# Hybrid attention, convolution and experts block: modulation rows spread by DMA, norm scale and shift applied behind a router with stationary weights

## The chip, the cores and the metric

One Trainium2 (trn2) chip, one core. The metric is device microseconds of one execution of the whole program; the kernel before ran three times, with a median of 1962.36 us (1960.22 to 1965.06).

## What is computed

One transformer block on 256 tokens of 2048 features, all in float32. Cut to what matters here:

```python
mod = (silu(c) @ w_ada + b_ada)[:, None, :]
sh1, sc1, g1, sh2, sc2, g2 = split(mod, 6)
h = rmsnorm(x, g_norm_mix) * (1 + sc1) + sh1
x = x + g1 * hybrid_mixer(h)           # attention over 64 chosen keys, short convolution, gates, @ w_o
h = rmsnorm(x, g_norm_ffn) * (1 + sc2) + sh2
g_logits = h @ w_rg + b_rg             # 4 groups
e_logits = h @ w_re + b_re             # 32 experts, the best 2 of the best group are taken
x = x + g2 * sum_of_chosen_experts(h)  # silu(h @ w_gate) * (h @ w_up) @ w_down, 512 wide
out = rmsnorm(x, g_norm_final)
```

## The kernel before

The program is written engine by engine: each engine has its own instruction stream, in the order of the text, and they meet in semaphores. A table, PLAN, holds for every stage how often each bank of PSUM and each weight slot is used; `filled` and `emptied` wait on a bank's counter, `claim` (on SP) waits for a weight slot. SP issues nearly all loads, in one order. Six slots of 2 MB (w0 to w5) hold the weights. The 256 tokens are two halves of 128.

The stages in order: modulation rows for the first norm, norm, keys and values, index scores and top-k, attention with convolution ("main"), the gates with the merge ("gate", 8 turns), the output projection ("out", 4 turns of two units of 256 columns), the second norm, the router, the route (choice of experts, ranks, a plan of tiles), and 32 expert tiles of 64 tokens. The other four modulation rows (g1, sh2, sc2, g2) are made beside "main", "gate" and "out" and kept in `modrow`, at partitions 0, 32, 64 and 96.

What the change touches:
- `spread_rows` (L1000 to L1005, called at L1010 and L1049) takes one partition of `modrow` to all 128 by a matmul with an identity column (L1004); ACT copies the four banks out (L653, L686). This is done three times ahead of "out" (g1, sh2, sc2) and once behind it (g2).
- Ahead of "out", ACT makes the high half of the merged activations (L646) and of the first weights (L641), DVE their low half (L1428) and PoolE that of the weights (L461). PE waits for all of DVE's before its first matmul of a unit, L1022, the modulation row of that unit; then come L1033 to L1035, three products for each chunk of 128.
- In "out", DVE multiplies each unit by g1 (L1440) and adds it to the residual (L1444), ACT sums the squares (L670). A ones-matmul (L1044, L1046) turns the partial sums of the modulation row, and DVE adds it to `modrow` (L1448).
- The second norm: DVE finishes the root (L1210 to L1216, with ACT's square root, L681), then writes h = x * root * gain (L1476) and adds the shift (L1478), in four pieces; PE transposes (L779), ACT copies (L691).
- The router (L1061) has the activations stationary and 36 columns moving; DVE adds the bias (L1494) and runs the route in a chain of dependent small operations, up to L1591. With the ranks it makes the mask of tile 0 (L1485).
- Each expert tile: PE gathers tokens by a mask (L1079), ACT copies them (L710), PE transposes (L1088), ACT copies the turned tokens (L715), PE runs gate and up (L1127), combines the tile before (L1102), runs down in two halves (L1113), and in between makes the gathered tokens of the next tile. DVE scales the down result (L1660) and adds combined rows to the residual (L1640).
- SP loads the first expert's weights only after the spread of g2 (L372).

## Time and profile before

| what | value |
|---|---|
| median of three executions | 1962.36 us |
| profiled execution, its own time | 1960.53 us |
| span of the profile | 1958.8 us |
| mean granted clock of TensorE | 0.968 |
| VectorE busy | 679.5 us (35%) |
| ScalarE busy | 415.6 us (21%) |
| GpSimd busy | 246.9 us (13%) |
| chain that ended last | PE 86%, DMA 6%, DVE 5% |
| read from HBM | 621.80 MB |

Times are counted from the start of the span. The difference between an execution's time and its span (1.7 us) lies around the profile. Busy time says how long an engine had work in flight and not whether anything waited for it; that is read from the chain of waits. The granted clock is a share of 2.4 GHz and has two levels, 1.0 and 0.5; a value between them is a stretch in which it changed.

### The profile page before, as it was taken

How to read it: one execution, taken by the hardware profiler on the slowest of the kernel's cores; microseconds unless marked ns; L12 is line 12 of the kernel's file. 1: busy time of each engine (PE TensorE's matmuls, PEld its weight loads, DVE VectorE, ACT ScalarE, POOL GpSimd, SP SyncE). 2: the span in 40 equal slices, each digit the busy share in tenths (PEclk: the TensorE clock that was granted, in tenths of full speed). 3: DMA queues.
4: the chain of work that ended last, by engine and by line, in shares of the span. 5: the costliest groups of instructions: out<-in, count | busy, mean ns of one | idle time of the engine just before them, and what ended most of it. 6: DMA issues, size and time to landing. Idle time of an engine off the chain costs nothing.

```text
span 1958.8 us, 26483 instructions
## 1 busy us (share of the span) xinstructions
PE 1833.9 (94%) x9923; PEld 1079.3 (55%) x9923; DVE 679.5 (35%) x1341; ACT 415.6 (21%) x598; POOL 246.9 (13%) x125
## 2 busy tenths in 40 slices
PE   4599899998999999997799999999999999999994
PEld 0178788886999998796433333333333333333331
DVE  0022786665353353245442222222222222222223
ACT  1001111112323322433121121121211211212111
POOL 1000000001544553671000000000000000000000
PEclk7899999999999999998799999999999999999998
DMA  9935687976577577795499999999999999999981
GB/s 398 408 117 189 197 284 233 301 232 194 178 245 255 179 237 259 233 292 230 186 386 423 423 418 417 413 421 420 413 416 419 420 417 416 420 412 419 421 366 44
DMA packets 230586, 624.31 MB, mean 319 GB/s; under 512 B 10241, under 2 KB 186393, under 8 KB 187033
## 3 DMA queue, kind: packets, MB, share of 16 engines
q1 hardware_dynamic: 228784, 619.34, 82.9%
q10 hardware_dynamic: 1772, 4.59, 0.6%
q8 instruction: 17, 0.28, 0.1%
q14 instruction: 13, 0.10, 0.0%
HBM read 621.80 MB, written 2.10 MB: 319 GB/s over the span
## 4 chain that ended last, share of the span: by engine, by line
PE 86%; DMA 6%; DVE 5%; issue 1%; ACT 1%; SPq 0%; DVEq 0%; ACTq 0%
PE bank_A L1127 23%; PE bank_T L1113 11%; PE bank_A L767 10%; PE bank_L L1079 6%; PE bank_L L964 6%; DMA weight_slots<-in_w_ada 6%; PE bank_OM L1102 4%; PE bank_A L980 3%; PE bank_A L981 3%; PE bank_A L979 3%; PE bank_T L1102 3%; DVE ada_acc L1226 2%; PE bank_L L1088 2%; PE bank_A L1141 1%; PE bank_A L1033 1%
## 5 line engine op out<-in xcount | busy, mean ns | idle before, releaser
L1127 PE MATMUL bank_A<-weight_slots,region_m 128*64 128x512 f32 x2048 | 452.0, 594 | 1.2 <-ACT region_m L715 1.2
L1127 PEld LDWEIGHTS bank_A<-weight_slots,region_m 128*64 128x64 f32 x2048 | 144.2, 137 | 299.1 <-issue 299.1
L767 PE MATMUL bank_A<-region_a,weight_slots 128*128 128x256 f32 (+1 forms) x1344 | 285.9, 374 | 2.3 <-DVE region_a L1254 2.2
L767 PEld LDWEIGHTS bank_A<-region_a,weight_slots 128*128 128x128 f32 x1344 | 251.0, 193 | 34.3 <-issue 6.4
L1113 PE MATMUL bank_T<-weight_slots,region_m 128*64 128x512 f32 x1024 | 232.3, 595 | 1.4 <-DVE region_m L1656 1.4
L1640 DVE TENSOR_TENSOR x_resid<-x_resid,bank_OM 128x512 f32<-128x512 f32 x130 | 83.5, 683 | 400.3 <-PE bank_OM L1102 400.3
L1226 DVE SCALAR_TENSOR_TENSOR ada_acc<-weight_slots,c_T,ada_acc 128x256 f32<-128x256 f32 x360 | 188.7, 524 | 12.9
L447 POOL TENSOR_TENSOR weights_low<-weight_slots,weights_high 128x1024 fp32r<-128x1024 f32 x64 | 157.7, 2474 | 199.1 <-ACT weights_high L599 197.4
L1660 DVE TENSOR_TENSOR region_m<-bank_T,probs_T 128x1024 f32<-128x1024 f32 x32 | 39.2, 1224 | 333.1 <-PE bank_T L1113 333.1
L979 PE MATMUL bank_A<-h_high,weights_high 128*128 128x256 f32 x512 | 147.9, 289 | 0.0
L981 PE MATMUL bank_A<-h_high,weights_low 128*128 128x256 f32 x512 | 144.9, 283 | 0.0
L980 PE MATMUL bank_A<-h_low,weights_high 128*128 128x256 f32 x512 | 144.9, 283 | 0.0
L1113 PEld LDWEIGHTS bank_T<-weight_slots,region_m 128*64 128x64 f32 x1024 | 70.6, 137 | 134.3 <-issue 132.6
L719 ACT ACTIVATE region_m<-bank_A 128x512 f32<-128x512 f32 x32 | 19.1, 597 | 543.7 <-PE bank_A L1127 543.7
L1079 PE MATMUL bank_L<-region_h,region_m 128*64 128x512 f32 x528 | 122.0, 604 | 1.1 <-DVE region_m L1485 1.1
L964 PE MATMUL bank_L<-region_b,weight_slots 128*128 128x256 f32 x512 | 114.7, 383 | 8.1 <-DMA weight_slots<-in_w_b_out 8.1
L964 PEld LDWEIGHTS bank_L<-region_b,weight_slots 128*128 128x128 f32 x512 | 97.2, 192 | 21.2 <-issue 8.4
L980 PEld LDWEIGHTS bank_A<-h_low,weights_high 128*128 128x128 f32 x512 | 98.2, 192 | 0.4
L979 PEld LDWEIGHTS bank_A<-h_high,weights_high 128*128 128x128 f32 x512 | 98.2, 192 | 0.4
L981 PEld LDWEIGHTS bank_A<-h_high,weights_low 128*128 128x128 f32 x512 | 98.2, 192 | 0.0
L790 PE MATMUL bank_OM<-weight_slots,c_T 128*32 128x512 f32 x256 | 45.2, 846 | 50.8 <-DMA weight_slots<-in_w_ada 38.4
L599 ACT ACTIVATE weights_high<-weight_slots 128x1024 fp32r<-128x1024 f32 x64 | 66.5, 1053 | 119.6 <-PE bank_A L981 87.6
(292 smaller groups left out, 1799.4 us busy)
## 6 DMA issues: line engine op xcount, KB each, us to landing
weight_slots<-in_w_e_gate SPq DMA_DIRECT2D x128, 1024.0 KB, 9.4
weight_slots<-in_w_e_up SPq DMA_DIRECT2D x128, 1024.0 KB, 11.4
weight_slots<-in_w_e_down SPq DMA_DIRECT2D x64, 2048.0 KB, 9.0
weight_slots<-in_w_ada SPq DMA_DIRECT2D x48, 2048.0 KB, 9.8
weight_slots<-in_w_in SPq DMA_DIRECT2D x38, 2048.0 KB, 13.7
weight_slots<-in_w_o SPq DMA_DIRECT2D x8, 2048.0 KB, 11.1
weight_slots<-in_w_a_up SPq DMA_DIRECT2D x16, 512.0 KB, 4.0
weight_slots<-in_w_b_out SPq DMA_DIRECT2D x8, 1024.0 KB, 7.9
```

Of the source, the lines that this page charges most:

```text
L447: g.tensor_tensor(ringL[:, m % 4], half_block(m), ringH[:, m % 4].bitcast(F32), ALU.subtract)\
L767: last = mm(bank[name][:, t0:S], w[:, k, j * P:(j + 1) * P], hT[:, k, t0:], start=(k == 0), stop=(k == KC - 1))
L964: last = mm(bank[name][:, 0:S], w[:, 8 * half + q, j * P:(j + 1) * P], src[:, q, :], start=(q == 0), stop=(q == 7))
L979: mm(o, wh, hH[:, k, :], start=(k == 0), stop=False)
L980: mm(o, wh, hL[:, k, :], start=False, stop=False)
L981: last = mm(o, wl, hH[:, k, :], start=False, stop=(k == KC - 1))
L1079: last = mm(pairL[g * TILE:(g + 1) * TILE, q * 512:(q + 1) * 512], pg[:, h, :], RH[:, at:at + 512], start=(h == 0), stop=(h == HALVES - 1) ...
L1102: mm(bank[banks[g]], pt[rows, h * P:(h + 1) * P], ysb[rows, q * 512:(q + 1) * 512], start=True, stop=True).then_inc(cmb_done, 1)
L1113: last = mm(pairT[g * TILE:(g + 1) * TILE, q * 512:(q + 1) * 512], actT[:, js, :], w[:, j, g, q * 512:(q + 1) * 512], start=(js == 0), sto ...
L1127: last = mm(A0[g * TILE:(g + 1) * TILE, :], hsel[:, ks % HC, ks // HC, :], w[:, g, k, :], start=(ks == 0), stop=(ks == KC - 1), skip_group ...
L1226: ins = v.scalar_tensor_tensor(out=dst, in0=w[:, k - k0, :], scalar=cs, in1=dst, op0=ALU.mult, op1=ALU.add)
L1640: v.tensor_tensor(o, o, bank[banks[n // 2 % len(banks)][g]], ALU.add).then_inc(add_done, 1)
```

## The change

- The spreads by matmul go. DMAs on SP's queue copy g1 and the scale of the second norm from `modrow`, now kept 32 times over, to all partitions, and later g2; the shift row goes to columns (`b2c`, 16 values in each partition). The bias rows are loaded 32 times over.
- The gain of the second norm is ready ahead of "out", and DVE writes x * gain (`xa`) inside its loop. The root and the shift are not applied there.
- PE transposes `xa` without waiting for the root; ACT and DVE copy in turn. The router has its weights stationary, in two column halves for even and odd chunks, and the shift goes through it as one column. The transposed logits (`lgT`) are turned by three matmuls with `pairs`, which add the halves. DVE applies the root and the bias on logits.
- The gather mask carries the root; the turned tokens get the shift as DVE copies them, in place of ACT, right behind the activations.
- SP loads the first expert's gate and up weights without waiting for the end of "out".

```diff
@@ SP
+            for n, src, col in ((0, o_v, 0), (2, ada_v, 5 * D), (1, o_v, UNIT)):
+                claim(f"w{n}", "out")
+                sp.dma_start(slot_view(n, KC), src[:, :, col:col + UNIT]).then_inc(slot_in[f"w{n}"], 16)
+            filled(sp, "A1", "gate", 7, 1)
+            emptied(sp, "M", "out")
+            for v, dst in ((0, g1B), (2, A2B)):
+                for j in range(4):
+                    sp.dma_start(dst[32 * j:32 * j + 32, :], modrow[32 * v:32 * v + 32, :]).then_inc(spread_in, 16)
+            for j in range(4):
+                sp.dma_start(b2c[32 * j:32 * j + 32, :],
+                             modrow[32 + j:33 + j, 512 * j:512 * j + 512].rearrange("o (p k) -> o p k", k=KC))\
+                    .then_inc(b2_in, 16)
+            claim("w3", "out")
+            sp.dma_start(slot_view(3, KC), ada_v[:, :, 5 * D + UNIT:5 * D + 2 * UNIT]).then_inc(slot_in["w3"], 16)
...
-            sp.wait_ge(full["T1"], before("T1", "spread2"))
...
+            for n in range(4):
+                load_in(n, 0, 0)
+            sp.wait_ge(full["T1"], before("T1", "shift"))
+            emptied(sp, "M", "norm2")
+            for g in range(2):
+                for j in range(2):
+                    rows = slice(64 * g + 32 * j, 64 * g + 32 * j + 32)
+                    sp.dma_start(g2s[rows, :], modrow[96:128, g * 1024:(g + 1) * 1024]).then_inc(g2_in, 16)
+            for n in range(2):
+                load_down(n, 0, 0)
+            load_expert(1, 1)
@@ ACT
-            for v in range(4):
-                act.dma_start(modrow[32 * v:32 * v + 1, :], b_ada[0:1, (2 + v) * D:(3 + v) * D])\
-                    .then_inc(modrow_in, 16)
...
+            for v in range(4):
+                act.dma_start(modrow[32 * v:32 * v + 32, :],
+                              b_ada[0:1, (2 + v) * D:(3 + v) * D].to_broadcast([32, D])).then_inc(modrow_in, 16)
...
-            for turn, dst in enumerate((g1B, B2B, A2B)):
-                for q, name in enumerate(("L0", "L1", "T0", "T1")):
-                    filled(act, name, "spread", 0, turn)
-                    a.activation(dst[:, q * 512:(q + 1) * 512], bank[name], ACT.Copy).then_inc(free[name], 1)
...
+            filled(act, "L0", "shift")
+            act.wait_ge(pairs_ready, 2)
+            for g in range(2):
+                r = slice(64 * g, 64 * g + GROUPS + EXPERTS)
+                a.activation(lgT[r, S:S + 1], bank["L0"][r, 0:1], ACT.Copy).then_inc(lgT_ready, 1)
+            act.wait_ge(lgT_ready, 2)
+            act.sem_inc(free["L0"], 1)
+            for n, name in enumerate(NORM2):
+                if n == 2:
+                    act.wait_ge(ms_ready, 2)
+                    a.activation(st[:, 4:6], st[:, 2:4], ACT.Sqrt).then_inc(root_ready, 1)
+                if n % 2 == 0:
+                    turned_back(act, a.copy, n, name)
@@ PE
-            for turn, v in enumerate((0, 1, 2)):
-                spread_rows(v, "spread", turn)
...
-            spread_rows(3, "spread2", 0)
-            transposes(h2, "norm2", h2_ready)
...
+            emptied(pe, "L0", "shift")
+            pe.wait_ge(b2_in, 16 * 4)
             pe.wait_ge(wr_ready, 2)
+            for k in range(KC):
+                g = k % 2
+                last = mm(bank["L0"][64 * g:64 * g + GROUPS + EXPERTS, 0:1], wr[:, k, :], b2c[:, k:k + 1],
+                          start=(k < 2), stop=(k >= KC - 2), skip_group_check=True)
+            last.then_inc(full["L0"], 1)
+            for n, name in enumerate(NORM2):
+                h, k = n // 4, (n % 4) * 4
+                pe.wait_ge(xa_ready, 15 + h)
+                emptied(pe, name, "norm2")
+                for q in range(4):
+                    last = nc.tensor.transpose(bank[name][:, q * P:(q + 1) * P],
+                                               xa[h][:, (k + q) * P:(k + q + 1) * P], ident[:, :])
+                last.then_inc(full[name], 1)
             for h in range(HALVES):
+                for name in NORM2[4 * h:4 * h + 4]:
+                    emptied(pe, name, "route")
                 for k in range(KC):
-                    last = mm(A0[:, 64 * h:64 * h + GROUPS + EXPERTS], h2T[:, k, h * P:(h + 1) * P], wr[:, k, :],
-                              start=(k == 0), stop=(k == KC - 1))
+                    g = k % 2
+                    last = mm(bank["L0"][64 * g:64 * g + GROUPS + EXPERTS, h * P:(h + 1) * P], wr[:, k, :],
+                              h2T[:, k, h * P:(h + 1) * P], start=(k < 2), stop=(k >= KC - 2),
+                              skip_group_check=True)
+            last.then_inc(full["L0"], 1)
+            pe.wait_ge(lgT_ready, 4)
+            for n in range(3):
+                t = lgT[:, n * P:(n + 1) * P] if n < 2 else lgT[:, S:S + 1].to_broadcast([P, P])
+                last = mm(A0[:, 64 * n:64 * n + GROUPS + EXPERTS], t, pairs, start=True, stop=True)
@@ DVE
+            dve.wait_ge(fgain_in, 16)
+            dve.wait_ge(spread_in, 16 * 8)
+            v.scalar_tensor_tensor(out=A2B, in0=A2B, scalar=1.0, in1=fgain, op0=ALU.add, op1=ALU.mult)\
+                .then_inc(gain2_ready, 1)
...
                         v.tensor_tensor(o, o, yb[:, h, :], ALU.add).then_inc(x2_ready, 1)
                         dve.wait_ge(x2_ready, i * 4 + 2 * b + h + 1)
+                        v.tensor_tensor(xa[h].rearrange("p (k q) -> p k q", k=KC)[:, :, bass.ds(i * 32 + b * 16, 16)],
+                                        o.rearrange("p (q k) -> p k q", k=KC),
+                                        A2B[:, bass.ds(at, UNIT)].rearrange("p (q k) -> p k q", k=KC),
+                                        ALU.mult).then_inc(xa_ready, 1)
...
-                    link(v.scalar_tensor_tensor(out=h2[:, h, ks, :], in0=x2, scalar=st[:, 6 + h:7 + h], in1=gain2,
-                                                op0=ALU.mult, op1=ALU.mult))
-                    v.tensor_tensor(h2[:, h, ks, :], h2[:, h, ks, :], shift2, ALU.add).then_inc(h2_ready, 1)
...
-                    last = v.tensor_scalar(pg[:, h, :], iota[:, :], cols[:, h, bass.ds(t + 1, 1)], None, ALU.is_equal)
+                    last = v.tensor_scalar(pg[:, h, :], iota[:, :], cols[:, h, bass.ds(t + 1, 1)],
+                                           st[:, 6 + h:7 + h], ALU.is_equal, ALU.mult)
...
-            link(v.tensor_tensor(lg, A3, gb[:, :].unsqueeze(1).to_broadcast([P, 2, GROUPS + EXPERTS]), ALU.add))
+            link(v.tensor_tensor(gb[:, :], bank["A0"][:, P:P + GROUPS + EXPERTS], gb[:, :], ALU.add))
+            for h in range(HALVES):
+                link(v.scalar_tensor_tensor(out=lg[:, h, :], in0=bank["A0"][:, 64 * h:64 * h + GROUPS + EXPERTS],
+                                            scalar=st[:, 6 + h:7 + h], in1=gb[:, :], op0=ALU.mult, op1=ALU.add))
...
+            def turned_evac(t):
+                dve.wait_ge(turned_done, t + 1)
+                v.tensor_tensor(hsel, pairL[:, :].rearrange("p (c g s) -> p c g s", c=HC, g=2),
+                                b2c.rearrange("p (g c) -> p c g", g=2).unsqueeze(3).to_broadcast([P, HC, 2, TILE]),
+                                ALU.add).then_inc(hsel_ready, 1)
...
                     .then_inc(act_ready, 1)
+                if not final:
+                    turned_evac(t + 1)
                 dve.wait_ge(slot_free["w5"], before("w5", "expert", t) + 2)
```

## Rows read from the trace of the kernel before

**Rows 1.** The page: busy time, share of the span, instructions.

```profile
PE 1833.9 (94%) x9923; PEld 1079.3 (55%) x9923; DVE 679.5 (35%) x1341; ACT 415.6 (21%) x598; POOL 246.9 (13%) x125
```

**Rows 2.** Chain of waits, 800 to 1060: start us, us, engine, tile, line.

```profile
905.57 0.13 PE bank_T L1035
...
928.17 13.86 PE bank_A L1061 x64
...
942.15 0.24 DVE region_b L1494
...
961.78 7.09 PE bank_A L1127 x32
...
992.15 6.87 PE bank_A L1127 x32
...
1022.30 6.87 PE bank_A L1127 x32
```

**Rows 3.** PE in order of time: start us, us, line, operation; idle before in brackets.

```profile
138.52 9.02 PE L846 MATMUL bank_A<-weight_slots,region_a 128*128 128x16 f32 x64
...
778.33 0.39 PE L997 MATMUL bank_OM<-ada_acc,ones 128*128 128x128 f32 x2
...
794.01 1.93 PE L1022 MATMUL bank_OM<-weight_slots,c_T 128*32 128x256 f32 x32
```

**Rows 4.** DVE and POOL in order of time, ahead of the projection.

```profile
780.62 6.79 DVE L1428 TENSOR_TENSOR merged_low<-region_m,merged_high 128x1024 fp32r<-128x1024 f32 x4
...
806.35 0.42 DVE L1440 TENSOR_TENSOR ik_diag<-bank_A,region_h 128x256 f32<-128x256 f32 x1 [18.93 <-PE bank_A L1035]
...
783.65 10.59 POOL L461 TENSOR_TENSOR out_weights_low<-weight_slots,out_weights_high 128x1024 fp32r<-128x1024 f32 x4 [19.95 <-ACT out_weights_high L641]
```

**Rows 5.** Stretches: length; busy PE, PEld, DVE, ACT, POOL; clock; DMA share; GB/s.

```profile
120.00:130.00 10.00, 10.00 (x48) 8.82 (x47) 0.00 (x0) 0.38 (x1) 0.00 (x0) 1.00 0.00 0
...
142.00:144.00 2.00, 2.00 (x20) 2.00 (x19) 0.00 (x0) 0.00 (x0) 0.00 (x0) 0.96 0.00 0
...
150.00:152.00 2.00, 2.00 (x11) 2.00 (x11) 0.00 (x0) 0.00 (x0) 0.00 (x0) 0.83 0.00 0
...
915.00:916.00 1.00, 0.00 (x0) 0.00 (x0) 0.96 (x2) 0.48 (x1) 0.00 (x0) 0.63 1.07 451
...
955.00:957.00 2.00, 2.00 (x10) 0.69 (x8) 1.83 (x6) 0.00 (x0) 0.00 (x0) 0.70 0.01 4
```

**Rows 6.** ACT and DVE in order of time, from the root to the copies.

```profile
907.23 1.28 ACT L681 ACT_TABLE_LOAD   x1
...
908.53 0.20 ACT L681 ACTIVATE stats<-stats 128x2 f32<-128x2 f32 x1
...
909.76 1.97 DVE L1476 SCALAR_TENSOR_TENSOR region_h<-x_resid,stats,region_b 128x1024 f32<-128x1024 f32 x1
...
926.47 0.60 ACT L691 ACTIVATE region_m<-bank_OM 128x512 f32<-128x512 f32 x1 [2.42 <-PE bank_OM L779]
```

**Rows 7.** Chain of waits: narrow groups at full clock, three places.

```profile
274.38 0.81 PE bank_OM L896 x12
...
808.08 1.86 PE bank_OM L1022 x32
...
987.33 1.02 PE bank_L L1088 x8
```

**Rows 8.** DVE in order of time: end of the route, scaling of down.

```profile
961.23 0.39 DVE L1591 TENSOR_REDUCE region_b<-region_b 128x7 f32<-128x224 f32 x1
...
992.20 1.22 DVE L1660 TENSOR_TENSOR region_m<-bank_T,probs_T 128x1024 f32<-128x1024 f32 x1 [10.49 <-PE bank_T L1113]
```

**Rows 9.** DVE in order of time: the adds of the last turn.

```profile
890.74 1.90 DVE L1444 TENSOR_TENSOR x_resid<-x_resid,ik_diag 128x256 f32<-128x256 f32 x1
...
904.28 0.42 DVE L1440 TENSOR_TENSOR ik_diag<-bank_T,region_h 128x256 f32<-128x256 f32 x1 [8.30 <-PE bank_T L1035]
...
904.74 0.42 DVE L1444 TENSOR_TENSOR x_resid<-x_resid,ik_diag 128x256 f32<-128x256 f32 x1
```

More of the change, by code:

```diff
@@ L287, in quarter, with turned_back @@
             return W[:, b, :].rearrange("p (k n) -> p k n", k=KC)[:, x * QC:(x + 1) * QC, :]
+        def turned_back(eng, copy, n, name):
+            h, k = n // 4, (n % 4) * 4
+            filled(eng, name, "norm2")
+            copy(h2T[:, k:k + 4, h * P:(h + 1) * P], bank[name].rearrange("p (k t) -> p k t", k=4))\
+                .then_inc(free[name], 1)
         block = ctx.enter_context(nc.Block())
@@ L464, in _ @@
                     pool.sem_inc(slot_free[f"w{b}"], 1)
+            pool.wait_ge(full["T1"], before("T1", "shift"))
+            g.memset(lgT, 0.0).then_inc(pairs_ready, 1)
+            g.tensor_tensor(pairs, ident[:, 0:GROUPS + EXPERTS], ident[:, 64:64 + GROUPS + EXPERTS], ALU.add)\
+                .then_inc(pairs_ready, 1)
             filled(pool, "A0", "route")
@@ L725, in tile @@
                 gather_evac(t + 1)
-                turned_evac(t + 1)
                 if not last:
@@ L769, in project @@
                 return last
-            def transposes(src, phase, ready=None):
-                for n, name in enumerate(("L0", "L1", "T0", "T1", "A0", "A1", "O", "M")):
-                    h, k = n // 4, (n % 4) * 4
-                    if ready is not None and k % HC == 0:
-                        pe.wait_ge(ready, 2 * h + k // HC + 1)
-                    emptied(pe, name, phase)
-                    for q in range(4):
-                        last = nc.tensor.transpose(bank[name][:, q * P:(q + 1) * P], src[:, h, k + q, :], ident[:, :])
-                    last.then_inc(full[name], 1)
             def mod_rows(i):
@@ L998, in _ @@
                     .then_inc(full["M"], 1)
-            def spread_rows(v, phase, turn):
-                for q, name in enumerate(("L0", "L1", "T0", "T1")):
-                    emptied(pe, name, phase, 0, turn)
-                    mm(bank[name], ident[:, 32 * v:32 * v + 1].to_broadcast([P, P]),
-                       modrow[:, q * 512:(q + 1) * 512], start=True, stop=True).then_inc(full[name], 1)
             emptied(pe, "M", "out")
-            for turn, v in enumerate((0, 1, 2)):
-                spread_rows(v, "spread", turn)
             pe.wait_ge(mT_ready, 16)
@@ L1167, in _ @@
             pe.wait_ge(pg_ready, 1)
+            emptied(pe, "L0", "expert")
             gather().then_inc(gather_done, 1)
@@ L1321, in mod_row @@
                 filled(dve, "M", phase, i, pos)
-                o = modrow[r:r + 1, bass.ds(at, UNIT)]
-                v.tensor_tensor(o, bank["M"][r:r + 1, 0:UNIT], o, ALU.add).then_inc(free["M"], 1)
+                o = modrow[r:r + 32, bass.ds(at, UNIT)]
+                v.tensor_tensor(o, bank["M"][r:r + 32, 0:UNIT], o, ALU.add).then_inc(free["M"], 1)
             dve.wait_ge(modrow_in, 64)
@@ L1479, in _, with two_back @@
-            leave("norm2")
+            def two_back():
+                for n in (1, 3):
+                    turned_back(dve, v.tensor_copy, n, NORM2[n])
+            inverse_root(0, ms_ready, root_ready, 2, two_back)
+            leave("norm2")
+            for n in (5, 7):
+                turned_back(dve, v.tensor_copy, n, NORM2[n])
+            filled(dve, "L0", "route")
+            dve.wait_ge(pairs_ready, 2)
+            r = slice(64, 64 + GROUPS + EXPERTS)
+            v.tensor_copy(lgT[r, 0:S], bank["L0"][r, 0:S]).then_inc(lgT_ready, 1)
@@ L1665, in _ @@
             leave("fold")
-            with dve.Fori(1, EXPERTS) as e:
+            with dve.Fori(1, EXPERTS - 1) as e:
                 tile(e)
+            tile(EXPERTS - 1, final=True)
             dve.wait_ge(plan_ready, 1)
```

117 lines of the change are left out of this document (47 added, 70 removed).

## Prediction

> **What bounds the kernel now.** I read the page first. TensorE (PE) is busy 94% of the span [rows 1], so the question is where it is not busy, or busy at half speed, around the changed lines. Next I read the chain of waits in order of time [rows 2]. From 961.78 us on it is PE alone: the second expert tile begins at 992.15 and the third at 1022.30, a period of 30.15 us with nothing between the pieces. Ahead of it stands a stretch in which the chain leaves PE. The output projection (L1033 to L1035) ends at 905.57 + 0.13 = 905.7 us, the router matmuls (L1061) run from 928.17 for 13.86 us, VectorE (DVE) starts on the logits at 942.15, and the first expert tile starts at 961.78. That is 56 us in which PE does little. A second hole lies ahead of the output projection [rows 3]: the last gate work issues at 778.33, the first projection work (L1022) at 794.01, and between them PE only spreads modulation rows. Whatever is cut in these two holes moves everything behind it, because the tiles behind are an unbroken PE chain.
>
> Third, the granted clock in narrow stretches [rows 5]. A stream of 16-column matmuls (L846) from 138.5 to 147.5 us [rows 3] ran at 2.4 GHz until 143.8 (0.96 in the stretch to 144) and then at 1.2 GHz; the dense work behind it got 2.4 GHz back at 150.7 (0.83 in the stretch from 150). Behind the output projection, where PE mostly waits, the clock fell at about 915.3 (0.63) and came back only at about 956.2 (0.70), with the first gather. So in these places 5.3 us of narrow matmuls lost the clock, and 3.2 us of dense work regained it.
>
> **Part 1, the spread ahead of the projection.** Twelve matmuls and twelve ScalarE (ACT) copies go. They kept the projection waiting until 794.01 [rows 3]. What is late next is the low half of the merged activations: DVE starts it at 780.62 and takes 6.79 us, to 787.4 [rows 4], and PE waits for all four pieces. PoolE's low weights start at 783.65, four in 10.59 us, so the first is there at 786.3 and the last at 794.24; the projection wants the last one only after three quarters of a unit, at about 798, so they cover. L1022 can start at 787.5: 6.5 us earlier. But PE now idles from 778.7 to 787.5, 8.8 us with nothing in it, so, as an idle PE has lost the clock too [rows 5], it starts at 1.2 GHz and works some 3.2 us at half speed, which gives 1.6 us back. Net 4.9 us (bounds 4 and 6.5).
>
> In place of it come 8 DMAs of 256 KB from SBUF to SBUF and 4 small ones, on SP's queue, ahead of the last load of slot w3. SP waits for the gate stage's last M release (about 780.6). No row shows such a copy. At the rate of [rows 5], 451 GB/s, 2 MB take 4.7 us; at a quarter of it, since each writes 32 partitions of 128, 19 us. The first result that needs them is waited for by DVE for 18.93 us, until 806.35 [rows 4]; with PE 4.9 us earlier that is 801.4. Both ends arrive by 801. Queued behind them is w3, wanted by PE at about 801.4 as well: at the fast end it lands near 793 + 5, no cost; at the slow end near 806, a single loss of 5 us. I take the fast end, as all rows of whole loads run near it, and keep 5 us for the range. The gain row product (L1459, moved ahead of the loop) stands in the same DVE idle time; without it, it would cost about 2.3 us. The bias rows become 1 MB in place of 32 KB but are issued at the end of the kv stage, where the queues are empty (DMA share 0.00 from 120 to 130, [rows 5]): nothing; uncovered, 2.3 us at the same rate.
>
> **Part 2, the product in the loop.** Each of the 16 half units gets one more DVE operation of 128x256. The add beside it takes 0.42 us free and 1.90 us while PoolE runs [rows 9]. The strided 128x1024 product of L1476 takes 1.97 us [rows 6], so a quarter is 0.5 us. DVE idles 8.30 us ahead of the last add's unit [rows 9], so in the loop this is covered; behind it only the last product (to about E + 1.2, E below) could count, and PE works on the shift until then. That the add is four times as long beside PoolE agrees with the Trainium skill (GPSIMD Engine Reference, its table of the engine), by which GpSimd shares its SBUF interfaces with VectorE when that has two SBUF inputs; by that rule the new product also waits for PoolE's operation of the moment, which the spare time still holds.
>
> **Part 3, behind the projection.** Let E be 905.97, the end of the old projection (905.7, [rows 2]) with some 0.3 us for its M sums. Before, DVE's first operation on logits came at E + 36.2. What goes is the spread of g2, the root on the path, four pairs of DVE operations of 2 us (the first at 909.76) [rows 6], and 64 router records of 13.86/64 = 0.217 us, each a 128-column weight load at half clock. The new sequence:
> - Shift: 32 records of one column. Nearest row, 32 records with 32-column weights in 1.86 us [rows 7]; bounds 1 and 3.5. To E + 2.0. ACT copies it twice, at 0.2 us as its other tiny operation [rows 6], and frees the bank: E + 2.65.
> - 32 transposes, one record each. Eight take 1.02 us at full clock [rows 7], so 4.1 us. The stream from E on is narrow, so I let the clock fall at E + 5.3, as it did in L846; about 11 are left at double price: to E + 8.0.
> - Eight copies of 0.60 us [rows 6], alternately ACT and DVE, ACT with a table load of 1.28 us and DVE with the root (5 x 0.2 us) between. They finish at about E + 8.7, and the first four by E + 6.
> - Router: 64 records, 36-column weights, 128 columns moving, alternating column halves. Nearest row: the values product, 64-column weights and 128 columns alternating, 12 in 0.81 us, 0.0675 each at full clock [rows 7]. At half clock 64 x 0.135 = 8.6 us: to E + 16.7. Bounds: 3.4 us at full clock and perfect overlap, 13.9 with no gain over before.
> - Logits copied by both engines (0.4 us and the signals: 0.65), three turning matmuls (6 records of 0.217, and their latency 0.2): 1.5. DVE starts at E + 18.8.
> Saved: 36.2 - 18.8 = 17.4 us (14 to 24).
>
> The swap itself is advised by the Trainium skill (TensorEngine Tiling (Array Packing), When to Use Tiling): with at most 64 moving columns, exchange stationary and streaming operand and tile the columns in two. The same page (Instruction Overhead) says that a matmul of one column costs as much as one of 60; by that the 32 shift records would take about 0.8 us at full clock, an estimate, instead of 1.9.
>
> **Part 4, route and first tile.** One operation of 0.24 us at L1494 becomes three linked ones of 0.2: 0.4 us lost. The turned copy moves from ACT to DVE. DVE is in its overflow arithmetic until 961.23 + 0.39 = 961.62 [rows 8], which starts with the first gather mask just as PE's gather does. ACT had made its copy beside that, and the tile started at 961.78 [rows 2]. Now the copy (128x1024 from PSUM with an SBUF operand, 1.22 us by L1660 [rows 8]; at worst 1.97 by L1476) comes after: 1.3 us lost (to 2.0). The PE chain from the mask on is otherwise unchanged.
>
> In the other tiles the turned tokens are ready at 987.33 + 1.02 = 988.35 and are wanted at 992.15 [rows 2, 7]: 3.8 us, covered by PE's second down half. DVE idles there (10.49 us ahead of L1660, [rows 8]), so 1.22 us is free, 32 times. Its cover ends at 3.8 us. The expert weights are issued earlier, but tile 0 had its slots loaded long ahead; no gain.
>
> **Sum.** 4.9 + 17.4 - 0.4 - 1.3 = 20.6 us. The profiled execution took 1960.53 us (span 1958.8 and 1.7 around it), so 1939.9; it lies 1.8 us under the median of 1962.36, by which a median would be 1941.8. I say 1941.
>
> **Rivals.** (a) The clock holds through transposes and router. For it: both move 128 columns with hardly a gap, where L846 moved 16. Against it: the gap while ACT frees the bank, and the one-column stream ahead. Then transposes end at E + 6.8, the router waits for the last copy, ends at E + 11.0, and DVE starts at E + 12.5: 6.3 us more, 1935. The Trainium skill (TensorE: Matmul & The Clock Gate, Part 1) says that activity releases the throttle, and a gapless stream is activity; the stream of L846 had no gap either and fell, so the trace only half agrees.
> (b) The SBUF copies are slow and w3 is late: 5 us less, 1946.
> (c) Slower than before: the turned copy on DVE outlasts its 3.8 us cover and the end of every tile waits for it. Each microsecond beyond costs 32 us, so from 3.8 + 26/32 = 4.6 us on the whole gain and 0.3% more is gone, 1968 or above. The nearest rows, 1.22 and 1.97 us, speak against it.
> (d) The clock after the projection comes back half way or the start of the projection gains nothing (some other wait for the merged halves or weights): 1938 to 1947, inside the range.
>
> **Chances.** Forecast with its own bounds (1937 to 1944) 0.50; (a) 0.25; (b) 0.10; (d) beyond those bounds 0.10; (c) 0.02; no change, since some wait not seen takes it all, 0.03. The range from (a) with its bounds to (b): 1932 to 1948. About 0.3%, 6 us, is what a measurement of this kernel can tell from no change. Faster 0.95, within it 0.03, slower 0.02.
>
> **What would show it.** Right: no PE gap behind the projection longer than 1 us until the logits are done; the projection starting 9 us after the last gate matmul, at a granted 0.5; DVE's bias operation 17 to 20 us after the projection's end; first tile start waiting for DVE's copy by about 1 us; tile period 30.15. Wrong: a granted 1.0 in the router, PE waiting for w3 at its second unit, or a tile period that is not 30.15 us.

## The result and the profile after

| | before | after |
|---|---|---|
| median, us | 1961.29 (1960.17 to 1965.06, 4 runs) | 1932.98 (1932.21 to 1937.41, 4 runs) |
| profiled execution, span, us | 1958.8 | 1931.7 |
| ratio after to before | | 0.9860 (95% interval 0.9847 to 0.9872) |

The change makes the kernel 28 us faster, to 8 us below the 1941 of the forecast. The time is inside the range of 1932 to 1948, 1 us above its lower end, and outside the forecast's own bounds of 1937 to 1944. The profiled executions differ by 27.1 us.

The page's row of busy time, after, to be set beside [rows 1]:

```profile
PE 1815.8 (94%) x9929; PEld 1066.0 (55%) x9929; DVE 720.3 (37%) x1389; ACT 374.6 (19%) x548; POOL 250.7 (13%) x127
```

DVE has 41 us more work and ACT 41 less, mostly the 33 turned evictions that changed engines (1.22 us each on DVE, 1.02 before on ACT). Totals tell nothing of where 27 us went. The chain of waits of the kernel after does (start us, us, engine, tile, line, count), from the projection's end to the first tile:

```profile
904.56 1.07 PE bank_L L1070 x8
...
908.25 3.64 PE bank_L L1079 x64
911.92 0.44 DVE region_a L1506
912.40 0.87 PE bank_A L1087 x6
...
924.67 6.20 PE bank_L L1104 x16
930.89 1.03 ACT region_a L749
931.97 1.11 PE bank_L L1113 x8
933.18 1.24 DVE region_m L1676
934.53 7.09 PE bank_A L1152 x32
```

The stretch that had 13.86 us of router in it [rows 2] now has 3.64. PE in order of time, after (start us, us, line, operation; in brackets the idle time before and what ended it):

```profile
778.63 0.39 PE L1018 MATMUL bank_OM<-ada_acc,ones 128*128 128x128 f32 x2
788.15 3.64 PE L1031 MATMUL bank_OM<-weight_slots,c_T 128*32 128x256 f32 x32 [9.13 <-DVE merged_low L1456]
...
902.28 0.39 PE L1055 MATMUL bank_OM<-ada_acc,ones 128*128 128x128 f32 x2
902.60 0.73 PE L1062 MATMUL bank_L<-mod_T,router_w 128*36 128x1 f32 x32
904.56 1.07 PE L1070 MATMUL bank_L<-ident,region_h 128*128 128x128 f32 x8 [1.24 <-ACTq L722]
```

And DVE behind the projection, after:

```profile
911.92 0.43 DVE L1506 COPY region_a<-bank_L 36x256 f32<-36x256 f32 x1 [2.27 <-PE bank_L L1079]
913.39 0.20 DVE L1522 TENSOR_TENSOR router_bias<-bank_A,router_bias 128x36 f32<-128x36 f32 x1 [1.05 <-PE bank_A L1087]
```

I cut both executions at the same four marks: the last M sum of the gate stage (the ones-matmul into bank M), the last M sum of the projection (its end is E), DVE's first operation on routed logits (the bias operation), and the first tile's first matmul. The second mark before:

```profile
905.74 0.39 PE L1046 MATMUL bank_OM<-ada_acc,ones 128*128 128x128 f32 x2
```

| from, to | before, us | after, us | gained |
|---|---|---|---|
| start to last M sum of the gate | 778.33 | 778.63 | -0.3 |
| to last M sum of the projection | 127.41 | 123.65 | 3.8 |
| to the bias operation | 36.41 | 11.11 | 25.3 |
| to the first tile | 19.63 | 21.14 | -1.5 |
| to the end | 997.02 | 997.17 | -0.15 |
| sum | 1958.8 | 1931.7 | 27.1 |

Nearly all that the forecast missed in size is in rows two and three. The granted clock says why. Stretches of the kernel after (length; busy PE, PEld, DVE, ACT, POOL; clock; DMA share; GB/s):

```profile
782.00:784.00 2.00, 0.00 (x0) 0.00 (x0) 2.00 (x3) 2.00 (x3) 0.05 (x1) 0.75 1.09 377
784.00:786.00 2.00, 0.00 (x0) 0.00 (x0) 2.00 (x2) 2.00 (x3) 2.00 (x1) 0.50 1.01 221
...
792.00:794.00 2.00, 2.00 (x13) 2.00 (x14) 0.11 (x1) 0.25 (x1) 2.00 (x2) 0.69 0.15 21
...
910.00:912.00 2.00, 1.87 (x36) 1.60 (x30) 0.08 (x1) 0.08 (x1) 0.00 (x0) 1.00 1.19 305
...
916.00:918.00 2.00, 0.00 (x0) 0.00 (x0) 1.67 (x10) 0.00 (x0) 0.00 (x0) 0.53 1.00 422
...
928.00:930.00 2.00, 2.00 (x8) 0.61 (x6) 1.86 (x5) 0.00 (x0) 0.00 (x0) 0.55 0.00 0
```

PE stood idle from 779 to 788, the clock fell at about 783 and came back at about 793.2 (0.69 in the stretch from 792 is 62% of it at the lower level), so some 5 us of projection ran at 1.2 GHz. Behind the projection the clock was 2.4 GHz through shift, transposes, router and turning, and fell only at about 916, when PE had been idle for 3 us; it came back at about 929.8, near the gather's end.

### The profile page after: what moved, and what is told of

It is laid out like the page before. It is cut to its first block, busy times and chain, and to the rows that moved or that the text cites. A ratio compares the mean times of both kernels' runs of the same rounds, so it can differ in the third digit from the quotient of the medians.

```text
span 1931.7 us, 26481 instructions
## 1 busy us (share of the span) xinstructions
PE 1815.8 (94%) x9929; PEld 1066.0 (55%) x9929; DVE 720.3 (37%) x1389; ACT 374.6 (19%) x548; POOL 250.7 (13%) x127
## 4 chain that ended last, share of the span: by engine, by line
PE 87%; DMA 6%; DVE 5%; issue 1%; ACT 0%; DVEq 0%; SPq 0%; ACTq 0%
PE bank_A L1152 23%; PE bank_T L1138 12%; PE bank_A L799 11%; PE bank_L L1104 6%; PE bank_L L985 6%; DMA weight_slots<-in_w_ada 6%; PE bank_OM L1127 4%; PE bank_A L1001 3%; PE bank_A L1000 3%; PE bank_A L1002 3%; PE bank_T L1127 3%; DVE ada_acc L1254 2%; PE bank_L L1113 2%; PE bank_A L1166 1%; PE bank_OM L1031 1%
## 5 line engine op out<-in xcount | busy, mean ns | idle before, releaser
L1676 DVE TENSOR_TENSOR region_m<-bank_L,mod_T 128x1024 f32<-128x1024 f32 x33 | 40.4, 1225 | 211.7 <-PE bank_L L1113 211.7
L500 POOL TENSOR_TENSOR out_weights_low<-weight_slots,out_weights_high 128x1024 fp32r<-128x1024 f32 x32 | 80.8, 2530 | 47.4 <-ACT out_weights_high L682 47.4
## 6 DMA issues: line engine op xcount, KB each, us to landing
weight_slots<-in_w_in SPq DMA_DIRECT2D x38, 2048.0 KB, 13.5
```

## The experiments

"Before" was measured again beside each set: 1960.96 us beside e1 to e4, 1960.89 beside e5 to e8, 1959.63 beside e9 to e12. Ratios are to those. The kernel after was not, so a difference of medians to its 1932.98 is uncertain by the 1.7 us by which "before" moved (1961.29 to 1959.63); differences within the traces are not.

### e1: the kernel before, with the clock held through its norm

The router's 13.86 us might be an effect of the low clock, of the stream's form, or both. Dummy matmuls (their result is overwritten) fill the four waits ahead of the transposes:

```diff
+            def keep_warm(name, n):
+                for _ in range(n):
+                    mm(bank[name], ident[:, :], xr[:, 0, 0:512], start=True, stop=True)
...
+                        keep_warm("M", 3)
```

> The kernel before with three idle-time matmuls of 512 columns (about 0.85 us each at full clock) put ahead of each of the four waits of the second norm; their result goes to a bank that is overwritten later. Theory (the old router was slow because PE had lost the clock while it waited for DVE's norm): granted clock 1.0 from 910 to the router, router 7 us if it holds and about 9 if it falls in the 36-column stream, instead of 13.9; the whole 5 to 8 us faster. Rival (the 128-column weight loads make the old router slow at any clock): router stays at 13 to 14 us and the kernel is no faster.

Measured: 1956.54 us, ratio 0.9976 (0.9966 to 0.9986). Stretches of this kernel, same columns:

```profile
915.00:920.00 5.00, 4.80 (x18) 2.35 (x17) 4.93 (x4) 1.25 (x3) 0.00 (x0) 1.00 1.00 423
...
927.00:929.00 2.00, 1.94 (x18) 1.97 (x18) 0.00 (x0) 1.11 (x1) 0.00 (x0) 1.00 1.06 451
929.00:931.00 2.00, 2.00 (x13) 2.00 (x12) 0.00 (x0) 0.00 (x0) 0.00 (x0) 0.53 0.95 397
```

Its router:

```profile
927.06 11.96 PE L1066 MATMUL bank_A<-router_w,region_m 128*128 128x36 f32 x64 [0.93 <-ACT region_m L691]
```

The clock was 1.00 up to the router and fell to 0.5 about 2 us into it: the router still took 12.0 us, where the theory had 7 to 9. Measured from the last M sum to the first tile the edit gave 2.7 us (53.35 in place of 56.04). The two spans differ by 6.4 us, and 3.2 of these are the exit stall told of under e9 (5.62 us in place of 8.85); the medians differ by 4.4. So this stream, with activations stationary and 36 columns moving, lost the clock that it began with, and dense work ahead didn't mend that.

### e2 and e3: the swap alone, and all but the swap

e2 is the kernel before with the router's operands exchanged and the logits turned back; e3 is the kernel after with the activations stationary again.

```diff
-                    last = mm(A0[:, 64 * h:64 * h + GROUPS + EXPERTS], h2T[:, k, h * P:(h + 1) * P], wr[:, k, :],
-                              start=(k == 0), stop=(k == KC - 1))
+                    g = k % 2
+                    last = mm(bank["L0"][64 * g:64 * g + GROUPS + EXPERTS, h * P:(h + 1) * P], wr[:, k, :],
+                              h2T[:, k, h * P:(h + 1) * P], start=(k < 2), stop=(k >= KC - 2),
+                              skip_group_check=True)
...
```

> The kernel before with the router alone swapped (weights stationary in two column halves, logits copied by both engines and turned by two matmuls); norm, root and shift as before. Theory (clock and swap are two separate gains): PE has idled for DVE, so the router runs at 1.2 GHz, 64 records at 0.11 us = 7.3 us instead of 13.9, less 0.7 for the copies and 1.0 for the turning: 4 to 5 us faster. Rival (the swap alone brings the short router of the changed kernel): router 3.6 us, 8 us faster or more.

> The changed kernel with the router alone turned back (activations stationary, 36 columns moving; only the shift column goes through the turning matmul). Theory (PE does not idle ahead of it, so it starts at full clock): 64 records at 0.109 = 7.0 us if the clock holds, about 9 us if the narrow stream loses it after some 5 us, and the copy and the turning go, so logits 2 to 4 us later than in the changed kernel. Rival (the swap is the whole gain): the old 13.9 us, 8 to 9 us later.

Measured: e2 1955.74 us, ratio 0.9963 (0.9950 to 0.9976); e3 1938.33 us, ratio 0.9886 (0.9867 to 0.9906). PE in order of time, e2:

```profile
933.34 5.39 PE L1072 MATMUL bank_L<-region_m,router_w 128*36 128x128 f32 x64 [0.89 <-ACT region_m L697]
```

its clock in the stretch from 935:

```profile
935.00:940.00 5.00, 4.37 (x56) 3.99 (x51) 0.43 (x1) 1.21 (x2) 0.05 (x1) 0.81 1.02 429
```

and e3, the router and the stretch from 910:

```profile
906.25 9.96 PE L1076 MATMUL bank_A<-router_w,region_m 128*128 128x36 f32 x64 [0.18 <-ACT region_m L296]
...
910.00:912.00 2.00, 2.00 (x14) 2.00 (x13) 0.00 (x0) 0.00 (x0) 0.00 (x0) 0.63 1.07 236
```

In e2 the bias operation comes 28.8 us behind E in place of 36.0: the swap alone gives 7.2 us. In e3 it comes 16.3 us behind E in place of 10.7: undone, the swap costs 5.6, more than the 2 to 4 us expected; e2's router of 5.4 us lies between its theory's 7.3 and its rival's 3.6. The two routers meet different clocks. e2's swapped router begins at 1.2 GHz and gets 2.4 back half way (0.81 in the stretch 935 to 940); e3's narrow one begins at 2.4 and loses it at about 910.5 (0.63 in the stretch 910 to 912). The other 19.7 us of part 3 (36.0 to 16.3) come with what left the path: the spread of g2, the root, and the eight DVE operations of 2 us. Of them 3.9 us are the router itself (13.86 us before, 9.96 in e3), which no longer begins at 1.2 GHz when PE doesn't wait ahead of it.

### e4: the first expert's loads

```diff
+            sp.wait_ge(full["T1"], before("T1", "shift"))
             for n in range(4):
                 load_in(n, 0, 0)
-            sp.wait_ge(full["T1"], before("T1", "shift"))
```

> The changed kernel with the first expert's gate and up loads held back until the end of the output projection, as before. Theory: 12.6 MB from about 905 us on at some 420 GB/s have landed by 935, and the last of them is wanted 18 us into the first tile, so no change (within 1 us) and first tile start at the same time. Rival (the expert stage is bound by its loads, and their earlier start is part of the gain): 8 to 12 us slower.

Measured: 1933.93 us, ratio 0.9858 (0.9841 to 0.9876). The earlier loads are worth nothing here, as forecast.

### e5: the clock ahead of the projection

```diff
+            emptied(pe, "T0", "out")
+            keep_warm("T0", 9)
             emptied(pe, "M", "out")
             pe.wait_ge(mT_ready, 16)
```

> The changed kernel with nine dummy 512-column matmuls in TensorE's hole between the last M sum and the spread projection (their bank is overwritten by the projection). In the changed kernel the granted clock fell at about 783.0 us and came back at about 793.2, and the projection from 788.15 on lost about 2.6 us by it. Theory (the clock is the cause of that loss): the clock stays near 1.0 through 784 to 794, the projection's first matmul still starts near 788.2, and everything behind it is 2 to 3 us earlier: about 1930.5. Rival (the pace there is set by the operands that the merged low-rank half and the spread copies bring, whatever the clock): no change, 1933 within 0.5.

Measured: 1929.69 us, ratio 0.9839 (0.9824 to 0.9854), the number that the theory gave, but not by its reason alone. PE in order of time, e5:

```profile
778.54 7.89 PE L794 MATMUL bank_T<-x_resid,ident 128*128 128x512 f32 x18
787.87 1.93 PE L1037 MATMUL bank_OM<-weight_slots,c_T 128*32 128x256 f32 x32 [1.44 <-DVE merged_low L1462]
...
932.13 8.78 PE L1158 MATMUL bank_A<-weight_slots,region_m 128*64 128x512 f32 x32 [2.19 <-DVE region_m L1682]
```

The projection starts at the same distance from the gate (9.55 us, after 9.52), its 32 narrow records take 1.93 us in place of 3.64, and from M sum to M sum it takes 121.71 in place of 123.65: 1.9 us. PE now waits 0.35 us for slot w3 at its second unit (802.30), so the lost clock had cost some 2.3. But of the 1.9 us 1.7 were given back. The first tile's 32 records of L1158 took 8.78 us there and not 7.09, since the clock was down to 0.5 around 935; from its turned eviction to the next 29.66 us went by, in the kernel after 27.96. What remains of the 3.3 us between the medians is the exit stall (5.60 us in place of 8.52, see e9).

### e6, e7, e8: the two chains ahead of the first tile

e6 puts `keep_warm("T0", 8)` behind the turning of the logits. e7 moves the first turned eviction up into DVE's overflow arithmetic:

```diff
                 link(v.tensor_reduce(cwc[:, h, 1 + EXPERTS:1 + EXPERTS + OVER], tmp7, AX, ALU.add))
+                if h == 0:
+                    turned_evac(0)
...
-            turned_evac(0)
```

e8 does both.

> The changed kernel with eight dummy 512-column matmuls in TensorE's hole behind the turning of the logits. In the changed kernel the clock fell at about 916.1 us; the one-hot gather took 6.20 us where the kernel before took 5.12, and the first tile's matmul followed the turned eviction of 1.23 us by 1.47. Theory (the two chains, TensorE's gather and VectorE's overflow arithmetic, end together at 933.0 in the changed kernel): the gather falls to about 3.6 us, but VectorE's route still ends at 933.0, the turned eviction then starts there and the gain is only that of the early one-column matmuls, about 1.2 us and at most 1.5: about 1932. Rival (the gather alone sets the first tile): 3.5 to 4 us, about 1929.

> The changed kernel with the first tile's eviction of the turned tokens put ahead of VectorE's overflow arithmetic for the second half of the experts, in place of behind all of it. Theory (the gather at half clock ends when VectorE does): the turned tokens are not there yet at that point, VectorE waits and its overflow arithmetic only moves behind; the first tile's matmul doesn't move by more than 0.5 us: about 1933. Rival (my prediction's reason for the late first tile, that VectorE is busy with the overflow arithmetic when the turned tokens come): the first tile starts 1.3 us earlier, 1931.7.

> The changed kernel with both: eight dummy matmuls in the route's hole, and the first turned eviction ahead of VectorE's overflow arithmetic. Theory (two chains that end together, so that only both edits free the first tile): gather about 3.6 us, and the first tile 3.5 to 4 us earlier, about 1929.2, more than the sum of the two edits alone (1.2 and 0). Rival (what the one edit alone gives is all): about 1932.

Measured: e6 1930.92 us (ratio 0.9841, 0.9825 to 0.9857), e7 1933.54 (0.9856, 0.9839 to 0.9873), e8 1929.42 (0.9839, 0.9822 to 0.9856). From the last M sum to the first tile the kernel after takes 32.25 us; e6 31.11, e7 32.27, e8 31.64. e7's theory held. e6's gain of 1.1 us did too, but its gather was not 3.6 us: by the stretches of e6,

```profile
920.00:922.00 2.00, 1.07 (x7) 0.65 (x6) 1.72 (x10) 0.20 (x1) 0.00 (x0) 1.00 1.08 459
922.00:924.00 2.00, 0.77 (x8) 0.66 (x9) 1.77 (x9) 0.00 (x0) 0.00 (x0) 0.82 0.94 397
924.00:926.00 2.00, 2.00 (x6) 0.65 (x8) 1.76 (x8) 0.00 (x0) 0.00 (x0) 0.50 0.79 336
```

the clock, 1.00 while the dummies ran, fell at about 923.3 in the short waits around the narrow rank matmuls. In e8 the same happens, and its theory falls: expected 3.5 to 4 us, got 0.6, its gather at half clock until about 930. And in e6 the first tile itself ran at half clock in part (29.60 us to the next turned eviction, not 27.96), so that it gained nothing by the second tile. Filling this one wait only moved the place where the clock fell.

### e9: a control for the dummies

All runs with dummies ended earlier behind the last tile, where nothing was changed. e9 has eight of them between two groups of the modulation's matmuls, at 74 us, where PE waits for weights.

> A control for the runs with dummy matmuls. All of them (e1_before_warm, e5, e6, e8) end 3.0 to 3.3 us sooner behind the last tile than the kernels without any: TensorE's idle time ahead of the closing combines, put down to issue, is 5.6 us in them and 8.5 to 8.9 in the others. Here eight of the same dummies stand near the program's start, between the third and the fourth group of the modulation's matmuls, where TensorE waits for weights anyway; they warm nothing that matters. Theory (the added instructions move the code behind them, and the stall at the loop's exit is shorter with it): the issue time ahead of the closing combines is 5.6 us, the first tile and everything ahead of it as in the changed kernel within 0.5 us, total about 1930. Rival (the stall has to do with the clock or the timing near the route): 8.5 us and 1933.

Measured: 1930.29 us, ratio 0.9847 (0.9833 to 0.9860). PE in order of time ahead of the closing combines, after:

```profile
1910.90 2.08 PE L1127 MATMUL bank_OM<-region_m,region_a 64*128 64x512 f32 x4 [8.52 <-issue]
```

and e9:

```profile
1908.72 2.08 PE L1132 MATMUL bank_OM<-region_m,region_a 64*128 64x512 f32 x4 [5.58 <-issue]
```

The stall is the short one, as the theory had it: about 3 us of TensorE's stall at the loop's exit go with eight more matmuls 1830 us earlier. That the moved code does it is the theory's reason and isn't shown. Of each result with dummies these 3 us have to be taken off; against e9's 1930.29, e5, e6 and e8 are the same kernel within their ranges. The kernel before has the long stall (8.85), so the change's own gain isn't touched by it.

### e10: part 1 undone

```diff
+            for turn, v in enumerate((0, 2)):
+                for q, name in enumerate(("L0", "L1", "T0", "T1")):
+                    emptied(pe, name, "spread", 0, turn)
+                    mm(bank[name], ident[:, 32 * v:32 * v + 1].to_broadcast([P, P]),
+                       modrow[:, q * 512:(q + 1) * 512], start=True, stop=True).then_inc(full[name], 1)
             pe.wait_ge(mT_ready, 16)
...
```

> The changed kernel with one part undone: the gate row g1 and the gain row are spread over the partitions by eight matmuls with a one-hot column and eight ScalarE copies, as before, and not by eight DMAs; the shift stays a column. Theory (TensorE stands in the spread's banks until ScalarE has copied the first row, and one row of the three of the kernel before is gone): the projection starts 1.5 to 3 us later than the changed kernel's 788.15, VectorE's merged low half at 787.7 being late next, and its end is 1 to 3 us later, since less of it runs at half clock. Rival (TensorE is held by VectorE's merged low half alone): start and end of the projection within 0.5 us of the changed kernel. If the exit stall moves with the code, the total moves by 3 us for that reason; the projection's end is what counts.

Measured: 1932.35 us, ratio 0.9863 (0.9848 to 0.9878). PE in order of time, e10:

```profile
786.98 1.98 PE L1028 MATMUL bank_L<-mod_rows,ident 128*128 128x512 f32 x4 [2.60 <-ACT region_h L692]
788.80 1.88 PE L1028 MATMUL bank_T<-mod_rows,ident 128*128 128x512 f32 x4
790.61 1.93 PE L1039 MATMUL bank_OM<-weight_slots,c_T 128*32 128x256 f32 x32
```

The start came 2.5 us later, as the theory had it, the end did not (1 to 3 us expected): from M sum to M sum 123.99 us, 0.3 more than with the DMAs. The spreading matmuls kept the clock at 1.00, so the later start ran at full speed. What part 1 gained, it gained by dropping the shift's row (12 matmuls to 8, 127.41 to 123.99: 3.4 us); the DMAs in place of the other eight brought 0.3 us. Here too the exit stall is the short one (5.62), so the run to compare totals with is e9, told of above: 1930.29 us, 2.1 lower, with ranges that meet (1930.08 to 1935.24 and 1929.93 to 1931.04). The traces can't place these 2.1 us: e10's profiled run is its fastest, 1930.08, and its span is the shorter one (1928.2, e9 1929.3). They stay open.

### e11: how long the turned eviction may be

Three more copies out of the same bank (2048, 512 and 512 columns, results unused) ahead of each turned eviction:

```diff
                 dve.wait_ge(turned_done, t + 1)
+                v.tensor_copy(RA[:, 2048:4096].rearrange("p (a b) -> p a b", a=2),
+                              pairL[:, :].unsqueeze(1).to_broadcast([P, 2, 1024]))
+                v.tensor_copy(ikd[:, :], pairL[:, 0:512])
+                v.tensor_copy(qs[:, :, :].rearrange("p a b -> p (a b)"), pairL[:, 512:1024])
```

> The changed kernel with three more VectorE copies out of the turned tokens' bank (2048, 512 and 512 columns a partition, results unused) ahead of each tile's eviction, so that the turned tokens are ready about 4.6 us after TensorE has turned them in place of 1.23. Theory (prediction: 3.8 us of TensorE work, the rest of the down matmuls, cover the eviction in each tile): each of 31 tiles gets longer by the excess of 0.7 to 1.0 us, 22 to 31 us in all, and the first by 3.4: about 1958 to 1967. Rival (the cover is longer, or the tile is paced by its weights' DMAs at about 400 GB/s with slack to spare): under 5 us, 1938. Other rival (no cover at all): 3.4 us a tile, 1933 + 109 = 2042.

Measured: 1976.17 us, ratio 1.0082 (1.0069 to 1.0096), slower than the kernel before. The period from turned eviction to turned eviction is 31.36 us and was 30.15. PE in order of time, e11, at the seam of two tiles:

```profile
965.82 1.09 PE L1113 MATMUL bank_L<-ident,region_a 128*128 128x128 f32 x8
...
967.06 3.65 PE L1138 MATMUL bank_T<-weight_slots,region_m 128*64 128x512 f32 x16
971.70 7.09 PE L1152 MATMUL bank_A<-weight_slots,region_m 128*64 128x512 f32 x32 [0.99 <-DVE region_m L1680]
```

The cover is 966.91 to 970.71, 3.8 us, as forecast. The four operations and their signals take 4.79 us, 0.99 beyond it, and 0.2 more is lost where PE starts again: 1.2 us at each of the 31 seams between tiles, 37 us, and 3.4 once ahead of the first tile (4.86 of waiting in place of 1.47). Behind that longer wait the clock was down to 0.5 (938 to 942), and the first 32 records took 9.75 us in place of 7.09. Together these are 43.4 us; the medians differ by 43.2. The theory's 22 to 31 us for the seams left out the signals and the restart, and it had nothing for the clock; its mechanism held, and both rivals fell.

### e12: all of it together

e5, e8, and two more groups of dummies, 2 behind the rank matmuls and 4 behind the first turned tokens.

> The changed kernel with everything that the runs point to: nine dummy matmuls ahead of the projection, eight in the hole behind the logits, two ahead of the gather, four behind the turned tokens, and the first turned eviction ahead of the second half's overflow arithmetic. Theory: projection's end 2.3 us earlier as in e5, bias to first tile 17.3 to 17.8 us in place of 21.1, the first tile at full clock (27.96 us between its turned eviction and the next, not 29.6), exit stall 5.6: profiled span about 1922 to 1923, time about 1924.5, faster than both kernels. Rival (the clock falls somewhere in the route whatever stands in the holes, as it did at 922 to 927 us in e6 and e8): no better than e5, 1929.5.

Measured: 1927.69 us (1925.18 to 1928.17, 5 runs), ratio 0.9830 (0.9817 to 0.9844), the fastest of all kernels here, 5.3 us below the kernel after; 2.7 of these are the exit stall by e9's median. PE in order of time, e12:

```profile
923.12 1.08 PE L1112 MATMUL bank_L<-region_h,region_m 128*64 128x512 f32 x4
...
927.90 1.09 PE L1121 MATMUL bank_L<-ident,region_a 128*128 128x128 f32 x8 [1.12 <-ACT region_a L749]
928.83 3.60 PE L794 MATMUL bank_T<-x_resid,ident 128*128 128x512 f32 x8
932.36 4.94 PE L1160 MATMUL bank_A<-weight_slots,region_m 128*64 128x512 f32 x22
```

The clock was 1.00 from 912 through the route, and the gather took 3.7 us. It fell 3 us short of the theory, 2 of them by a slip of mine: a dummy is two records of 0.44 us, so four of them took 3.6 us, and I had reckoned half. DVE had the turned tokens out at 929.10 + 1.22 = 930.3 us; PE was in dummies until 932.4. With two in place of four those 2 us should go as well; that wasn't run. PE also waits 0.69 us for w3 at its second unit (803.51).

## Why the prediction was right, and where its steps were not

**The number.** 1932.98 us lies in the range because the range reached down to rival (a), which had a chance of 0.25; the forecast proper, clock lost behind the projection, missed, and part 3's 25.3 us lies outside its own 14 to 24. The sign named for being wrong, a granted 1.0 in the router, is there (1.00 from 910 to 912), and the bias operation came 10.7 us behind the projection and not 17 to 20. Part 1's error of 1.1 us the other way made the total look a little better.

**Which waits go.** Right: both holes were where the chain said, the order of waits is the forecast one, and from the first tile on nothing changed (30.15 us a tile, 997.17 us to the end against 997.02).

**Part 1, 4.9 us: came out at 3.8.** The start moved by 6.2 us (forecast 6.5, with merged low as what is late next: [9.13 <-DVE merged_low] shows it). The failed term is the price of the clock: "3.2 us at half speed, which gives 1.6 back" was taken from the recovery behind L846, where the dense stream got the clock back in 3.2 us; here it took 5.1, and the loss was 6.2 - 3.8 = 2.4 us (e5: 1.9 of it comes back, and 0.35 goes in the wait for w3). The step also gave the credit to the wrong half of the edit. The 12 matmuls were not all worth removing: e10 shows that eight of them back cost 0.3 us, since they held the clock that their removal loses.

**The SBUF copies.** They ran at 221 to 238 GB/s (784 to 792), half the rate I took from whole loads, 2 MB in about 9 us and not 4.7. That is between my two ends of 4.7 and 19 us; DVE's gain product waited for them until 793.89, and w3 was not late. Rival (b) had the slowness in part and not the consequence, but the margin was small: SP had spent from 780.98 to 792.93 on issuing the twelve copies, 3.77 us of it on the four of 2 KB, and issued w3 only then. In e5, with the second unit 2 us earlier, w3 was late by the 0.35 us told above. Whether the eight copies were paced by their transfers (DMA share 1.0) or by their issuing (8.1 us) isn't separated.

**Part 2.** The product took 0.61 to 0.65 us, not 0.5, and was covered as said. The prediction also had it wait for PoolE's operation of the moment: in the kernel after none of the 16 did, as the add ahead (1.70 us in the mean) had done the waiting; in e5 one took 2.51 us beside a running PoolE operation.

**Part 3, 17.4 us: came out at 25.3.** This is the step that failed in size. Against its own working:

| | forecast | measured |
|---|---|---|
| shift, 32 one-column records | 1.9 us, to E + 2.0 | 0.73 us, to E + 0.7 |
| transposes begin, end | E + 2.65, E + 8.0 | E + 1.9, E + 5.6 |
| clock falls | E + 5.3 | E + 13.5 |
| router, 64 records | 8.6 us, to E + 16.7 | 3.64 us, to E + 9.2 |
| bias operation | E + 18.8 | E + 10.7 |

The step was "I let the clock fall at E + 5.3, as it did in L846". L846 moves 16 columns; I used it as the nearest row for streams of 128. In e1 and e3 the router with 36 moving columns lost the clock as L846 did. The swapped router, with 128 moving in two column halves, kept it in the kernel after and got it back in e2, and the transposes ahead of it, 128 moving under 128-column weights, kept it too (904 to 908). The router at full clock was then 0.057 us a record, 3.64 us, near the lower bound of 3.4 for the 64 that I had written down and not taken. Rival (a) (the clock holds; bias at E + 12.5; 1935) is what happened, and it was still 1.8 us too slow. The shift ended 1.3 us sooner than reckoned, of which the wait behind it took back 0.6 (1.24 us, I had 0.65): I priced one-column records at 0.058 us by a row with 256 columns moving, and they cost 0.023. The transposes give 0.4 (3.7 us, I had 4.1), the router and its wait for the last copy 0.6 (3.6 us, reckoned 4.2). The Trainium skill (TensorEngine Tiling (Array Packing), Instruction Overhead) has a one-column matmul cost as much as one of 60, an estimate of 0.8 us for the 32; by that rule, the trace agrees. By the Trainium skill (TensorE: Matmul & The Clock Gate, Part 1) activity releases the throttle. The stretch behind the projection agrees; by the same rule the gapless streams of L846 and of e3's router should have kept the clock too, and they lost it, so there the measurement decides.

**Part 4, 0.4 + 1.3 us: came out at 1.5, by another reason.** I had DVE late by its overflow arithmetic. e7 takes that away and gains nothing: the gather ran at half clock (6.20 us, before 5.1), and the turned tokens came just as DVE was through (0.18 us of idling ahead of L1676). Of the 1.5 us, 1.1 is the gather and 0.3 the longer copy and its signals; the two more linked operations took 0.5, but the gather began only 0.1 later behind the bias operation. e6 shows the other half: with the gather faster, DVE's [2.47] is what is waited for. The two chains end within 0.2 us of each other, and either alone looks like the cause. The cover of 3.8 us in the other tiles is right to 0.1 us (e11).

**Sum.** Forecast 20.6 us; 27.1 in the profiles. Too little by 7.9 in part 3, too much by 1.1 in part 1, and 0.3 of start to start, 0.15 at the end and a saving of 0.2 in part 4 between: 20.6 + 7.9 - 1.1 - 0.3 - 0.15 + 0.2 = 27.15.

**Open.** Why the exit stall has two lengths: e9 shows that it changes with instructions far ahead of it and not with the clock near the route, not by what rule. And the streams that lost the clock differ from the swapped router in columns moving, width of the weights and column halves at once; which of them matters isn't separated.

## What to carry to other kernels

Before pricing a stretch behind an idle or narrow one, look in the windows for a stream of the same form (columns moving, width of the weights, halves in use), not for one of the same length: here the streams of 16 and 36 moving columns lost the clock, those of 128 kept it, and that was 6 of the 8 us of this forecast's error (its distance from rival (a)). Work taken out of a hole ahead of dense work can pay in clock nearly what it saves; ask what the hole's matmuls were holding up. And give every experiment that adds instructions a control that adds the same ones where they do nothing.

## What the runs showed of the hardware that I had not expected

- A router of 64 records with 128x128 stationary activations and 36 moving columns lost 2.4 GHz within 2 to 4 us of starting with it (e1, e3: 12.0 and 9.96 us); with 36-column weights and 128 columns moving, alternating halves, it took 3.64 us at 2.4 GHz, and in e2 it regained 2.4 GHz from 1.2 on its way (5.4 us).
- Copies within SBUF that write 32 partitions each ran at 221 to 238 GB/s, in the same queue where weight loads ran at 400 to 450.
- Eight dummy matmuls at 74 us took 3 us off a stall at 1905 us (e9: 5.58 in place of 8.52).
